# A fused decoder layer on eight cores: head pairs with row-half rope scores, a folded pooling weight, x^T loaded as such, and a new order of the stages

## The chip, the cores and the metric

One Trainium2 chip, all 8 cores, no communication between them: each core computes 4 of the 32 sequences with the same program. The time is the device time in microseconds (us) of the slowest core. Engines are named as in the profile: PE (TensorE matmul), PEld (its weight loads), DVE (VectorE), ACT (ScalarE), POOL (GpSimd), SP (SyncE, which here only issues DMAs).

## The reference

```python
h = x @ w_in                                     # 1024 -> 2368
x_q, x_kv, k_rope_raw, gate_a, u_pool, gate_b = split(h)   # 512,256,64,512,512,512
q  = rms_norm(x_q) @ w_uq                        # 4 heads of 128 (nope) + 64 (rope)
kv = rms_norm(x_kv) @ w_ukv                      # 4 heads of 128 (k nope) + 128 (v)
s  = (q_nope k_nope^T + rope(q_rope) rope(k_rope)^T) * 192**-0.5     # causal
y_a = softmax(s) @ v * silu(gate_a)
pooled = trailing mean of u_pool over 2/4/8/16 tokens, by channel group, minus u_pool
y_b = (pooled @ pool_w per group) * pool_scale * silu(gate_b)
out = layer_norm(2**0.25 * x + concat(y_a, y_b) @ w_out) * ln_g + ln_b
```

2048 tokens and 1024 channels per sequence; one rope key is shared by the four heads.

## The kernel before, in words

A core goes through its 4 sequences in 4 groups of 512 tokens each (`tg` 0 to 3), 16 groups in all. Everything is written out in one order of instructions per engine; `op` (L85) adds a semaphore wait for each reader and writer of a buffer that has not been waited for, also for a write behind a write on the same engine (PE excepted). Matmul operands are bf16, results lie in eight PSUM banks of 128x512 float32.

For one group the order is:

1. Input projection, channels on the partitions (`inproj_chunk`, L356): a chunk of 128 channels is 8 matmuls of 512 columns (L360). 4 chunks of `u` (evicted by ACT, pooling windows on DVE, L380 to L390), 4 + 4 gate chunks (Silu on ACT, L401, L405), 4 `xq` and 2 `xkv` chunks (each evicted twice by ACT: a copy and a square), 1 chunk of the rope key together with its rotated copy. Squares are summed by matmuls with ones (L420 to L429). Banks come from `ringA`, five banks in turn.
2. Queries (L486): per head 4 matmuls for the nope part and 4 for [rope; rotated rope], evicted by DVE into `qn` (L490) and `qr` (L493). `qr` has 128 rows: the rope halves multiplied by cos and sin, and `kdup` holds the rotated key twice, so one matmul over 128 rows makes the rope score. Then K (L498, evicted by DVE L501), V (L507, DVE L510), and the pooled channels times `pool_w` (L517, DVE L519).
3. Attention (L552): for head after head and key block of 128 after key block, a score tile of 128 keys x 512 queries = one nope matmul (L559) + one rope matmul (L562) + on the diagonal a mask matmul (L566); exp on ACT (L568, with a bias column) into `pT`; two steps later four matmuls of 129 columns (L537) add exp times [V, 1] into two PSUM banks. Scores take four banks in turn (`ringS`). At the end of a head DVE divides by the sum (L545, L547).
4. `emit_xT` (L337, L340): 32 PE transposes of the next group's x, which a casting DMA on POOL's queue has brought. Then 16 transposes of the attention output (L583) and the gate product (L585).
5. Output projection (L595): 8 runs of 8 matmuls; DVE adds the residual (L599) and takes statistics (L603, L606); ACT makes 1/sigma (L610 to L614); DVE normalises (L621 to L626); SP stores. These DVE steps run beside the input projection of the next group.

ACT reloads its function tables twice per group (L408, L616). The x rows for the residual come by SP's queue.

```python
ringA = [0, 1, 5, 6, 7]
ringS = [0, 1, 2, 3]
```

Of the kernel before, what the change touches and what calls it, by code (L numbers as in the profile page):

```python
# [107 lines left out]
def build_nc(nseq=NSEQ):  # L108
    nc = bass.Bass("TRN2", target_bir_lowering=False)
# [574 lines left out]
```

How the kernel before makes its waits and increments, by code:

```python
def _wait_deps(E, reads, writes):  # L57
    deps = []
    for b in reads:
        if b.w is not None:
            deps.append(b.w)
    for b in writes:
        if b.w is not None:
            deps.append(b.w)
        deps.extend(b.r.values())
    for t in deps:
        if t.eng is E and E.is_pe:
            continue
        if E.seen.get(t.key, 0) >= t.val:
            continue
        E.h.wait_ge(t.sem, t.val)
        E.seen[t.key] = t.val
# [12 lines left out]
def op(E, fn, reads=(), writes=(), inc=True):  # L85
    _wait_deps(E, reads, writes)
    ins = fn()
    if inc:
        E.n += 1
        ins.then_inc(E.sem, 1)
        tok = Tok(E.sem, E.name, E.n, E)
    else:
# [15 lines left out]
def build_nc(nseq=NSEQ):  # L108
# [514 lines left out]
                       reads=[bf(f"xres{xs}"), bf(f"mvb{xs}"), bf(f"mvc{xs}")], writes=[bf(f"xres{xs}")])  # L623
                    op(DVE, lambda xs=xs: nc.vector.tensor_tensor(out=xres[:, xs, :], in0=xres[:, xs, :], in1=lng_bc[:], op=ALU.mult),
                       reads=[bf(f"xres{xs}"), bf("consts")], writes=[bf(f"xres{xs}")])
                    op(DVE, lambda xs=xs: nc.vector.tensor_tensor(out=xres[:, xs, :], in0=xres[:, xs, :], in1=lnb_bc[:], op=ALU.add),
                       reads=[bf(f"xres{xs}"), bf("consts")], writes=[bf(f"xres{xs}")])
                    dma(SP, st_sem[xs], out[si, t0:t0 + 128, :], xres[:, xs, :], reads=[bf(f"xres{xs}")])
        while tail_pending:
            tail_pending.pop(0)()
        for xs in range(4):
            nc.sync.wait_ge(st_sem[xs].sem, st_sem[xs].n)
    return nc
```

## Time and profile before

| what | value |
|---|---|
| runs | 1595.66, 1600.43 and 1720.3 us, median 1600.43 us |
| span of the profiled execution (first to last instruction, slowest core) | 1588.4 us |
| median less that span | 12.0 us |
| spans of the eight cores | 1580.6 to 1588.4 us |
| busy share of PE, DVE, ACT, POOL | 91%, 64%, 46%, 3% |

The span is what the rows below add up to; the 12 us lie around it (start and end of the execution) and are added to every sum. The busy share of PE is a share of an average: a reported matmul lasts longer than its distance to the next one, since matmuls are pipelined, so distances between starts are used for prices.

### The profile page before, as it was taken

To read this page: it belongs to the slowest core of one execution; us is meant where nothing else is said; L and a number is where in the kernel's file an instruction comes from. 1 tells how busy PE (TensorE), PEld (TensorE's weight loads), DVE (VectorE), ACT (ScalarE), POOL (GpSimd) and SP (SyncE) were. 2 spreads that over 40 slices of the span, in tenths; PEclk is the share of its full clock that TensorE was granted. 3 is DMA by queue.
4 is the path that set the end of the run, shared out by engine and by line. 5 is a ranking of instruction groups with operands and counts; after the bars stand their busy time and mean duration, and the time that the engine had idled before them with its cause. 6 is when DMAs were issued, how large, how long until landed. Compare 5 with 4: busy or idle time off the path is not lost.

```text
span 1588.4 us, 27584 instructions; the slowest of 8 cores (1580.6 to 1588.4 us)
## 1 busy us (share of the span) xinstructions
PE 1446.7 (91%) x8992; PEld 737.5 (46%) x8992; DVE 1016.6 (64%) x1850; ACT 735.9 (46%) x1393; POOL 41.7 (3%) x81
## 2 busy tenths in 40 slices
PE   1959998999999989998998999999899899999994
PEld 1424453645544454453644445464454445445462
DVE  1288677385478767567177876738537876856717
ACT  0413543646552544543834354374565254454382
POOL 2000000000000000000000000000000000000000
PEclk9969999999999999999999999999999999999997
DMA  9923122120131312022022212213012121300201
GB/s 141 206 52 101 39 54 87 28 107 8 28 113 28 113 28 106 8 41 100 2 67 73 72 69 41 100 23 112 8 28 107 34 106 29 112 8 14 93 2 53
DMA packets 40747, 100.88 MB, mean 64 GB/s; under 512 B 6176, under 2 KB 11936, under 8 KB 40608
## 3 DMA queue, kind: packets, MB, share of 16 engines
q1 hardware_dynamic: 23968, 75.29, 13.2%
q0 software_dynamic: 16640, 23.83, 10.1%
q8 instruction: 76, 1.25, 0.3%
q14 instruction: 63, 0.52, 0.1%
HBM read 89.37 MB, written 33.55 MB: 77 GB/s over the span
## 4 chain that ended last, share of the span: by engine, by line
PE 73%; DVE 13%; issue 6%; DMA 4%; ACT 3%; DVEq 0%; SPq 0%; ACTq 0%
PE pb L360 28%; PE pb L595 13%; PE pb L537 9%; PE pb L559 7%; PE pb L562 7%; PE pb L486 4%; DVE Vaug L510 2%; DVE Kn L501 2%; DMA kdup<-pool_w 2%; DVE yT L519 2%; DVE qr L493 2%; DVE xT L340 1%; DVE qn L490 1%; PE pb L337 1%; DMA gq<-q_norm_g 1%
## 5 line engine op out<-in xcount | busy, mean ns | idle before, releaser
L360 PE MATMUL pb<-xT,w_in_bf 128*128 128x512 bf16 x2432 | 542.4, 380 | 1.0 <-DVE w_in_bf L295 1.0
L568 ACT ACTIVATE pT<-pb,smalls 128x512 bf16<-128x512 f32 (+3 forms) x640 | 372.2, 625 | 275.7 <-PE pb L562 175.8
L360 PEld LDWEIGHTS pb<-xT,w_in_bf 128*128 128x128 bf16 x2432 | 236.9, 98 | 284.1 <-issue 4.7
L559 PE MATMUL pb<-qn,Kn 128*128 128x512 bf16 (+3 forms) x640 | 230.8, 361 | 19.8 <-DVE yT L519 18.6
L537 PE MATMUL pb<-Vaug,pT 128*128 128x129 bf16 x2176 | 233.7, 223 | 11.3 <-DVE rs L545 2.7
L562 PE MATMUL pb<-qr,kdup 128*128 128x512 bf16 (+3 forms) x640 | 230.6, 360 | 0.0
L595 PE MATMUL pb<-w_out_bf,yT 128*128 128x512 bf16 x1024 | 223.6, 379 | 1.4 <-DVE yT L585 1.2
L537 PEld LDWEIGHTS pb<-Vaug,pT 128*128 128x128 bf16 x2176 | 160.6, 99 | 134.0 <-issue 49.1
L545 DVE RECIPROCAL rs<-pb 128x2 f32<-128x2 f32 x128 | 21.7, 170 | 272.5 <-PE pb L537 269.7
L595 PEld LDWEIGHTS pb<-w_out_bf,yT 128*128 128x128 bf16 x1024 | 99.0, 98 | 120.4 <-issue 2.6
L610 ACT ACTIVATE mv<-mv,smalls 128x1 f32<-128x1 f32 x64 | 19.0, 297 | 287.5 <-DVE mv L606 287.5
L486 PE MATMUL pb<-xq_bf,w_uq_bf 128*128 128x512 bf16 x512 | 116.3, 385 | 15.4 <-DVE scrX L456 14.3
L599 DVE SCALAR_TENSOR_TENSOR xres<-xres,pb 128x512 f32<-128x512 f32 x128 | 88.0, 687 | 29.8 <-PE pb L595 23.5
L603 DVE BATCH_NORM_STATS2 stats<-xres 128x6 f32<-128x512 f32 x128 | 88.8, 694 | 13.9 <-DVE xres L599 0.9
L486 PEld LDWEIGHTS pb<-xq_bf,w_uq_bf 128*128 128x128 bf16 x512 | 49.3, 99 | 74.9 <-issue 20.1
L624 DVE TENSOR_TENSOR xres<-xres,lng_bc 128x1024 f32<-128x1024 f32 x64 | 78.4, 1225 | 7.1 <-DVE xres L621 0.5
L626 DVE TENSOR_TENSOR xres<-xres,lnb_bc 128x1024 f32<-128x1024 f32 x64 | 78.4, 1225 | 6.7
L559 PEld LDWEIGHTS pb<-qn,Kn 128*128 128x128 bf16 x640 | 64.0, 100 | 35.9 <-issue 30.1
L337 PE MATMUL pb<-mats_bf,xbf 128*128 128x128 bf16 x512 | 40.5, 223 | 38.5 <-DVE xT L340 27.9
L380 DVE TENSOR_TENSOR pws<-pws 128x512 f32<-128x512 f32 (+1 forms) x96 | 66.9, 696 | 10.0
L456 DVE TENSOR_TENSOR scrX<-pb,tabT 128x512 f32<-128x512 f32 x16 | 11.1, 691 | 95.5 <-PE pb L360 95.5
L405 ACT ACTIVATE sgb<-pb 128x512 bf16<-128x512 f32 x64 | 38.3, 598 | 72.2 <-PE pb L360 72.2
(85 smaller groups left out, 1374.7 us busy)
## 6 DMA issues: line engine op xcount, KB each, us to landing
xres<-x SPq DMA_DIRECT2D x64, 512.0 KB, 5.9
out<-xres SPq DMA_DIRECT2D x64, 512.0 KB, 3.0
xbf<-x POOLq DMA_DIRECT2D x64, 256.0 KB, 6.0
w_in_bf<-w_in POOLq DMA_DIRECT2D x4, 1024.0 KB, 33.4
scrX<-positions SPq DMA_DIRECT2D x16, 256.0 KB, 3.3
w_out_bf<-w_out POOLq DMA_DIRECT2D x1, 2048.0 KB, 54.5
Vaug<-w_uq SPq DMA_DIRECT2D x1, 1536.0 KB, 17.3
Kn<-w_ukv SPq DMA_DIRECT2D x1, 1024.0 KB, 23.5
```

Of the source, the lines that this page charges most:

```text
L360: op(PE, lambda kc=kc, bi=bi: nc.tensor.matmul(banks[bi][:], lhsT=w_in_bf[:, kc, c0:c0 + 128], rhs=xT[:, kc, :], start=(kc == 0), stop=(kc ...
L380: op(DVE, lambda dst=dst, src=src, lo2=lo2, sh=sh, L=L: nc.vector.tensor_tensor(out=dst[:, lo2:L], in0=src[:, lo2:L], in1=src[:, lo2 - sh: ...
L486: op(PE, lambda kc=kc, bi=bi, h=h, c0=c0: nc.tensor.matmul(banks[bi][:], lhsT=w_uq_bf[:, kc, h, c0:c0 + 128], rhs=xq_bf[:, kc, :], start=( ...
L537: op(PE, lambda ql=ql, pb=pb, gcol=gcol: nc.tensor.matmul(banks[pb][:, gcol:gcol + 129], lhsT=pT[:, slot, ql * 128:(ql + 1) * 128], rhs=Va ...
L559: op(PE, lambda bi=bi, kb=kb, c0=c0, h=h: nc.tensor.matmul(banks[bi][:, c0:TG], lhsT=Kn[:, h, kb * 128:(kb + 1) * 128], rhs=qn[:, h, c0:TG ...
L562: op(PE, lambda bi=bi, kb=kb, c0=c0, h=h, j=j: nc.tensor.matmul(banks[bi][:, c0:TG], lhsT=kdup[:, kb * 128:(kb + 1) * 128], rhs=qr[:, h, c ...
L568: op(ACT, lambda bi=bi, slot=slot, c0=c0: nc.scalar.activation(out=pT[:, slot, c0:TG], in_=banks[bi][:, c0:TG], func=AF.Exp, bias=zero_col ...
L595: op(PE, lambda c=c, bi=bi, half=half, tt=tt: nc.tensor.matmul(banks[bi][:], lhsT=yT[:, c, tt * 128:(tt + 1) * 128], rhs=w_out_bf[:, c, ha ...
L599: op(DVE, lambda bi=bi, half=half, xs=xs: nc.vector.scalar_tensor_tensor(out=xres[:, xs, half * 512:(half + 1) * 512], in0=xres[:, xs, hal ...
L603: op(DVE, lambda half=half, xs=xs: nc.vector.bn_stats(out=stats[:, xs, half * 6:(half + 1) * 6], in_=xres[:, xs, half * 512:(half + 1) * 5 ...
L624: op(DVE, lambda xs=xs: nc.vector.tensor_tensor(out=xres[:, xs, :], in0=xres[:, xs, :], in1=lng_bc[:], op=ALU.mult), reads=[bf(f"xres{xs}" ...
L626: op(DVE, lambda xs=xs: nc.vector.tensor_tensor(out=xres[:, xs, :], in0=xres[:, xs, :], in1=lnb_bc[:], op=ALU.add), reads=[bf(f"xres{xs}") ...
```

## The change

Work that goes or moves:

- x^T comes from the host in that layout (`x_t`, one casting DMA of 2 MB per group on POOL's queue, two buffers), so the 32 transposes and their eviction go.
- `pool_w` is multiplied into the `u` columns of `w_in` once (`fold_u`, in group 0), so L517 and L519 go; `window` writes the gated result itself. `ubuf` has two slots for the four channel groups.
- Queries: the rope parts of all heads are two chunks (4 matmuls each). DVE makes cos and sin products and eight sums of 32 partitions each, so that `qr` has a head pair's two heads on rows 0 to 63 and 64 to 127.
- Attention goes by head pairs: per key block two nope matmuls, then two rope matmuls over 64 rows each. Scores have three banks in turn, two per step. The mask matmul is replaced by an `affine_select` on POOL after exp. exp has no bias column.
- V is evicted by ACT. The normalisation is an ACT step and two POOL steps per 128 tokens instead of three on DVE.
- Order: `g_phase(i)` (gates, rope key, queries, transposes of the previous attention output), the whole of group i's attention, then `b_units(i)`: `u` and windows of group i, `xq`, `xkv`, K and V of group i + 1 and the output projection of group i - 1. The first number of each entry is not used.
- `b_units` has two banks in turn, `g_phase` five. Weights come in host layouts with long rows; the first group's `xkv`, `xq`, K, V come ahead of the loop.

```diff
+RING_B = [6, 7]
+RING_G = [6, 7, 0, 1, 2]
+PVB = [3, 4, 5]
...
+def unit_qrope(ring):
+    bis = []
+    for t in range(2):
+        bi = next_bank(ring)
+        bis.append(bi)
+        for kc in range(4):
+            mm(bi, banks[bi][:], w_uqr_bf[:, kc, t, :], xq_bf[:, kc, :], kc == 0, kc == 3, XQ + [bf("w_uq")], kc == 3)
+    for t in range(2):
+        tt(cs[:, t, :], cs[:, t, :], rinvq[:], ALU.mult, ...)
+    a, b = bis
+    for k, (src, t) in enumerate(((a, 0), (b, 1), (a, 1), (b, 0))):
+        tt(scr[:, k, 0:TG], banks[src][:], cs[:, t, :], ALU.mult, ...)
+    for h in range(4):
+        p, r = divmod(h, 2)
+        for t in range(2):
+            tt(qr[64 * r + 32 * t:64 * r + 32 * t + 32, p, :], scr[32 * h:32 * h + 32, 2 * t, 0:TG],
+               scr[32 * h:32 * h + 32, 2 * t + 1, 0:TG], ..., [bf(f"qr{p}")])
...
+def ln_apply(i, t):
+    act(xres[:, t, :], xres[:, t, :], AF.Identity, ..., scale=rstd[:, t:t + 1], bias=nmr[:, t:t + 1])
+    tt(xres[:, t, :], xres[:, t, :], lng_bc[:], ALU.mult, ..., E=POOL)
+    tt(xres[:, t, :], xres[:, t, :], lnb_bc[:], ALU.add, ..., E=POOL)
+    dma(SP, d_st[t], out[si, t0:t0 + 128, :], xres[:, t, :], reads=[X])
...
+def step(p, kb):
+    for hh in range(2):
+        sb_.append(state["s"] % 3)
+        state["s"] += 1
+        slots.append(state["pt"] % 6)
+        state["pt"] += 1
+    for hh in range(2):
+        mm(sb_[hh], banks[sb_[hh]][:, c0:TG], Kn[:, h, ksl], qn[:, h, c0:TG], True, False, ..., False)
+    for hh in range(2):
+        r = slice(64 * hh, 64 * hh + 64)
+        mm(sb_[hh], banks[sb_[hh]][:, c0:TG], kdup[r, ksl], qr[r, p, c0:TG], False, True, ..., hh == 1)
+    for hh in range(2):
+        act(pT[:, slots[hh], c0:TG], banks[sb_[hh]][:, c0:TG], AF.Exp, ..., scale=SCALE)
+        if j >= 0:
+            op(POOL, lambda ap=ap: nc.gpsimd.affine_select(out=ap, in_=ap, ...), reads=[P], writes=[P])
+    pend.append((p, kb, slots))
...
+            step(p, kb)
+            if len(pend) > 2:
+                pv(*pend.pop(0))
...
+def g_phase(i):
+    act(smalls[:, 4:5], smalls[:, 2:3], AF.Silu, ...)
+    for t in range(2):
+        act(cs[:, t, :], cs[:, t, :], AF.Sin, ...)
+    for c in range(4):
+        unit_gate(i, C_GB, sgb, "sgb", c, R)
+    unit_kr(i, R)
+    unit_qrope(R)
+    for h in range(4):
+        unit_qn(h, R)
+    if i > 0:
+        unit_oT(0, R)
+        unit_oT(1, R)
+        load_res(i - 1)
+    for c in range(4):
+        unit_gate(i, C_GA, sga, "sga", c, R)
+    act(smalls[:, 5:6], smalls[:, 0:1], AF.Ln, ...)
...
+# b_units(i): u0 u1 window0 u2 window1 u3, xq0 window2 xq1 xq2 window3 xq3 (of i + 1), ssq(4),
+#   xkv0 xkv1, ssq(2), col, table(i + 1), load_x(i + 2), then for i > 0 eight unit_out(i - 1) and ln_stat,
+#   then four times: unit_k, unit_v (of i + 1), ln_apply(i - 1)
+for i in range(NT):
+    g_phase(i)
+    for _, f in attn_steps(i):
+        f()
+    for _, f in b_units(i):
+        f()
```

In the last group `b_units` is the output projection of group 14, `u` and the windows; the output projection of group 15 follows with its normalisation tile by tile.

## Rows read from the trace of the kernel before

**Rows 1.** The page, section 1: busy us and share of each engine.
```profile
PE 1446.7 (91%) x8992; PEld 737.5 (46%) x8992; DVE 1016.6 (64%) x1850; ACT 735.9 (46%) x1393; POOL 41.7 (3%) x81
```
**Rows 2.** The page, section 4: the chain that ended last, by engine.
```profile
PE 73%; DVE 13%; issue 6%; DMA 4%; ACT 3%; DVEq 0%; SPq 0%; ACTq 0%
```
**Rows 3.** The chain in order of time: start us, length us, what.
```profile
122.76 13.97 PE pb L595 x64
...
225.02 20.73 PE pb L360 x96
...
500.89 13.97 PE pb L595 x64
...
881.15 13.92 PE pb L595 x64
```
**Rows 4.** Timeline of PE in attention, full clock: start us, us, line, shape.
```profile
1139.82 0.38 PE L559 MATMUL pb<-qn,Kn 128*128 128x512 bf16 x1
...
1140.25 0.39 PE L537 MATMUL pb<-Vaug,pT 128*128 128x129 bf16 x4
1140.48 0.38 PE L559 MATMUL pb<-qn,Kn 128*128 128x512 bf16 x1
```
**Rows 5.** Timeline at an attention's start: last score matmul, exp, first value matmuls.
```profile
1244.21 0.22 PE L566 MATMUL pb<-mats_bf 128*128 128x128 bf16 x1
...
1244.53 1.56 ACT L568 ACTIVATE pT<-pb,smalls 128x512 bf16<-128x512 f32 x3 [12.29 <-PE pb L566]
...
1245.36 0.65 PE L537 MATMUL pb<-Vaug,pT 128*128 128x129 bf16 x4
```
**Rows 6.** Groups of instructions by line and shape, ACT: busy us, mean ns.
```profile
L568 ACT ACTIVATE pT<-pb,smalls 128x512 bf16<-128x512 f32 x448 | 293.7, 689 | 266.7 <-PE pb L562 175.8 <-PE pb L566 70.9 <-PE pb L537 16.0
...
L401 ACT ACTIVATE sga<-pb 128x512 bf16<-128x512 f32 x64 | 38.3, 598 | 72.1 <-PE pb L360 72.1
...
L568 ACT ACTIVATE pT<-pb,smalls 128x128 bf16<-128x128 f32 x64 | 23.6, 369 | 5.5 <-PE pb L566 4.5
...
L616 ACT ACT_TABLE_LOAD x16 | 20.5, 1283 | 0.3
```
**Rows 7.** Timeline of ACT, two evictions of one bank.
```profile
1106.20 0.58 ACT L437 ACTIVATE xq_bf<-pb 128x512 bf16<-128x512 f32 x1
1106.67 0.59 ACT L441 ACTIVATE sq_bf<-pb 128x512 bf16<-128x512 f32 x1
```
**Rows 8.** Groups of instructions by line and shape, DVE: busy us, mean ns.
```profile
L599 DVE SCALAR_TENSOR_TENSOR xres<-xres,pb 128x512 f32<-128x512 f32 x128 | 88.0, 687 | 29.8 <-PE pb L595 23.5 <-DVE stats L603 0.5
L626 DVE TENSOR_TENSOR xres<-xres,lnb_bc 128x1024 f32<-128x1024 f32 x64 | 78.4, 1225 | 6.7
...
L459 DVE TENSOR_TENSOR kdup<-scrX,tabu 64x512 bf16<-64x512 f32 x16 | 10.9, 683 | 1.7
```
**Rows 9.** Timeline of DVE: ops with (L380) and without a wait for the one before.
```profile
79.57 0.69 DVE L380 TENSOR_TENSOR pws<-ubuf 128x514 f32<-128x514 f32 x1
80.37 0.69 DVE L380 TENSOR_TENSOR pws<-pws 128x512 f32<-128x512 f32 x1
...
1120.59 0.68 DVE L490 TENSOR_TENSOR qn<-pb,rinvq 128x512 bf16<-128x512 f32 x1
1121.19 0.68 DVE L493 TENSOR_TENSOR qr<-pb,tabT 128x512 bf16<-128x512 f32 x1
```
**Rows 10.** Timeline of PE and a table by stretch (PE, PEld, DVE, ACT, POOL, PEclk, DMA) behind a wait.
```profile
1133.80 0.59 PE L559 MATMUL pb<-qn,Kn 128*128 128x512 bf16 x1 [2.46 <-DVE yT L519]
...
1133.80:1138.90 5.10, 5.10 (x19) 2.30 (x20) 3.63 (x7) 2.76 (x4) 0.00 (x0) 0.50 0.00 0
```
**Rows 11.** Groups of instructions, POOL: the two longer memsets.
```profile
L311 POOL MEMSET Vaug<- 128x64 bf16 x1 | 0.4, 383 | 30.3 <-DVE w_uq_bf L308 30.3
L213 POOL MEMSET ubuf<- 128x64 f32 x1 | 0.2, 151 | 0.0
```
**Rows 12.** The page, section 2: GB/s moved, 40 slices of 39.7 us.
```profile
GB/s 141 206 52 101 39 54 87 28 107 8 28 113 28 113 28 106 8 41 100 2 67 73 72 69 41 100 23 112 8 28 107 34 106 29 112 8 14 93 2 53
```

More of the change, by code:

```diff
@@ L630, in build_nc, with mm, act @@
-        while tail_pending:
-            tail_pending.pop(0)()
-        for xs in range(4):
-            nc.sync.wait_ge(st_sem[xs].sem, st_sem[xs].n)
+        def mm(bi, out_ap, lhsT, rhs, start, stop, reads, inc, **kw):
+            op(PE, lambda: nc.tensor.matmul(out_ap, lhsT=lhsT, rhs=rhs, start=start, stop=stop, **kw),
+               reads=reads, writes=[bbuf[bi]], inc=inc)
+        def act(out_ap, in_ap, func, reads, writes, **kw):
+            op(ACT, lambda: nc.scalar.activation(out=out_ap, in_=in_ap, func=func, **kw), reads=reads, writes=writes)
@@ new lines, in unit_col @@
+        def unit_col(ring):
+            bi = next_bank(ring)
+            for c in range(2):
+                for t in range(4):
+                    mm(bi, banks[bi][:, t:t + 1], sq_bf[:, c, t * 128:(t + 1) * 128], ones[:, 0:1], c == 0 and t == 0, c == 1,
+                       [bf(f"sq{c}"), bf("mats")], c == 1 and t == 3, skip_group_check=True)
+            act(rinvcol[:], banks[bi][:, 0:4], AF.Ln, [bbuf[bi], bf("smalls")], [bf("rinvcol")], bias=eps_rms, scale=1.0 / 256)
+            act(rinvcol[:], rinvcol[:], AF.Exp, [bf("rinvcol")], [bf("rinvcol")], scale=-0.5)
@@ new lines, in evict_pv @@
+        def evict_pv(p, b):
+            slots = ((0, 1, 2), (3, 4, 5), (6, 7))[b]
+            n = len(slots)
+            bi = PVB[b]
+            v = banks[bi][:, 0:129 * n].rearrange("p (s c) -> p s c", s=n)
+            r0 = p * 8 + slots[0]
+            R = bf(f"rs{p}_{b}")
+            op(DVE, lambda: nc.vector.reciprocal(out=rs[:, r0:r0 + n], in_=v[:, :, 128]), reads=[bbuf[bi]], writes=[R])
+            k = 0
+            while k < n:
+                hh, q0 = divmod(slots[k], 4)
+                m = min(4 - q0, n - k)
+                h = 2 * p + hh
+                tt(po[:, q0:q0 + m, h * 128:(h + 1) * 128], v[:, k:k + m, 0:128],
+                   rs[:, r0 + k:r0 + k + m].unsqueeze(2).to_broadcast([128, m, 128]), ALU.mult,
+                   [bbuf[bi], R], [bf(f"po{q}") for q in range(q0, q0 + m)])
+                k += m
@@ new lines, in build_nc @@
+        for c in range(2):
+            unit_xkv(0, c, RING_G)
+        unit_ssq(2, rinvkv, "rinvkv", RING_G)
+        unit_col(RING_G)
+        for c in range(4):
+            unit_xq(0, c, RING_G)
+        unit_ssq(4, rinvq, "rinvq", RING_G)
+        for h in range(4):
+            unit_k(0, h, RING_G)
+            unit_v(0, h, RING_G)
+        dma(POOL, dsem("wut1"), stg_wut[1], w_ut[:, 2:4, :], writes=[bf("yTb1")])
+        load_x(1)
+        dma(POOL, dsem("w_out"), w_out_bf[:], w_out, writes=[bf("w_out")])
@@ new lines, in build_nc @@
+        dma(SP, dsem("lng"), lng_bc[:], ln_g[0:1, :].broadcast_to([128, 1024]), writes=[bf("lng")])
+        dma(SP, dsem("lnb"), lnb_bc[:], ln_b[0:1, :].broadcast_to([128, 1024]), writes=[bf("lnb")])
+        for i in range(NT):
[4 more added lines that the diff above has]
+                f()
+        last = NT - 1
+        unit_oT(0, RING_G)
+        unit_oT(1, RING_G)
+        for t in range(4):
+            for half in range(2):
+                unit_out(last, t, half, RING_G)
+            ln_stat([t])
+            ln_apply(last, t)
@@ L634, in build_nc @@
+        for t in range(4):
+            nc.sync.wait_ge(d_st[t].sem, d_st[t].n)
     return nc
```

798 lines of the change are left out of this document (376 added, 422 removed).

## The prediction

> **What bounds the kernel now.** I read the page's busy shares first, then the chain of waits, then PE's timeline over one group. PE is busy 91% of the 1588.4 us span and carries 73% of the chain, DVE 13% [rows 1, 2]. The reader should see PE streaming almost without a break: 96 projection matmuls follow each other in 20.73 us, 0.216 us each [rows 3]; in attention, from one nope score matmul to the next, 0.66 us pass [rows 4], which is 2 x 0.216 plus four value matmuls of about 0.0575. PE never waits for exp there, since it has four score banks for one tile at a time. The exception is a run of DVE evictions ahead of some attentions: PE stood 2.46 us and then ran at a granted clock of 0.50, the 1.2 GHz level, for 5.1 us [rows 10]. One sequence, output projection of its first group to that of the next sequence's first, takes 881.15 - 500.89 = 380.3 us [rows 3]. So the kernel is bound by PE's own streams, and an edit that shortens them pays only if PE doesn't begin to wait. That is the question for the new order, which puts each kind of work in a block of its own.
>
> **What PE loses in work.** Per group: 8 query matmuls (32 become 24) and 4 of `pool_w`, 12 x 0.216 = 2.6 us; 32 transposes, about 2.4 us at the 0.0575-0.08 us of short matmuls; the mask matmuls, 16 x 0.0575 = 0.9 us; and one rope matmul in four of a pair's score matmuls if the two row halves run side by side. A full pair step is then 3 x 0.216 + 8 x 0.0575 = 1.11 us of streams instead of 1.32.
>
> **Attention: what PE gains in waits.** There are 8(tg + 1) pair steps per group: 80 per sequence, 32 of them on the diagonal, 48 full. With three banks for two tiles per step, the second nope matmul of a step writes the bank that the first exp of the step before reads, and the rope matmuls and both exps stand behind it. This is a loop: nope 0.216; rope to the end of its result 0.38, as a 512-column matmul is reported [rows 4]; 0.10 to exp (matmul ends 1244.43, exp starts 1244.53 [rows 5]); exp; 0.14 back (exp ends 1244.53 + 0.69 = 1245.22, value matmul 1245.36 [rows 5, 6]). The old exp takes 0.689 with its bias column; Silu, same shape without a column, 0.598 [rows 6]. exp without one is not in the trace: bounds 0.598 and 0.689, I take 0.60, the nearest row. Sum 1.43 us per full step. That exceeds PE's 1.11 and ACT's two exps (0.47 apart at the least, 1106.20 to 1106.67 [rows 7]), so the loop decides and PE stands 0.3 us per step. On the diagonal each 128 columns less take 0.054 off either matmul and (0.689 - 0.369)/3 = 0.107 off exp [rows 6]: 1.43, 1.22, 1.00, 0.79, together 4.44 per head pair. Before the first exp ACT finishes the last gate (0.17 drain, 0.10, 0.6), loads its table (1.28 [rows 6]) and runs a dummy: 2.4 us after PE's last gate matmul. Behind the last exp come its mask and the last value matmuls, 1.1 us. An attention so takes 2 x (4tg x 1.43 + 4.44) - 0.8 + 3.5 = 11.6 + 11.4tg us: 11.6, 23.0, 34.5, 45.9, 115 per sequence.
>
> The mask on POOL stands in no row. POOL wrote 64 contiguous floats in 0.151 and 64 strided bf16 in 0.383 us [rows 11]; 128 elements scale to 0.30 and 0.77. I take 0.30, since the tile is contiguous: two per step, 0.6, lie under the diagonal loop's mean of 1.11. At 0.77 POOL would set the pace: (1.54 - 1.11) x 8 x 16 = +55 us, the upper end; below nothing isn't possible, the mask matmul is already taken off.
>
> **`g_phase`.** 96 matmuls and 16 transposes are 21.7 us of streams. But DVE is in order, and its queue is rope key, query rope, query evictions. The rope key's result is there at 40 x 0.216 + 0.27 = 8.9 us. From there: two products, sum and copy 2.4; cos and sin times 1/rms 1.3; four products 2.4 (0.60 apart [rows 9]); eight sums into `qr`, each a writer behind a writer of the same buffer, which costs 0.80 apart as in L380 [rows 9], though only 32 partitions wide (64 partitions took 0.683 [rows 8], no less than 128): 6.3; first `qn` eviction 0.7. That ends at 22.0 us. PE is through with its queries and first transposes at 16; the second transposes need the bank of that first `qn`, five turns back: PE stands 6 us. Then 0.5 of transposes and 32 gate matmuls, 6.9. A wait of 2.46 us was followed by 5.1 us at half clock [rows 10], so I add 2.5. `g_phase`: 32 us.
>
> **`b_units`.** Two banks in turn, evicted in 0.17 + 0.10 + 0.6 + 0.14, 1.0 us (1.5 where ACT reads twice), against 1.73 for the other chunk: mostly hidden. Not hidden: `u3` must wait for window 1 to free the slot (0.5); the sums of squares for the last square (0.8 and 1.3), the first output matmuls for the bank of an Ln (0.9) and DVE, which comes from 16.6 us of windows and 6.3 us of table (0.6). 18.9 us of streams and these are 23; eight output runs 13.8. On DVE an output run costs 0.69 + 0.1 + 0.69 = 1.5 [rows 8], under 1.73. Then K and V: their evictions stand behind `ln_stat` on ACT and DVE, 3.0 us behind the last output matmul, and afterwards ACT puts a 1.1 us normalisation between the V evictions; 3.5 us of streams take 7.9. `b_units`: 45 us, 36 of them streams.
>
> **Off the path.** The 2 MB x^T DMA replaces four of 512 KB in the same queue, two groups ahead; its wait for free `xT` and POOL's for its slots are over a group early. The residual loads stand in SP's queue behind the stores, which wait for POOL, and are needed an attention later. Eight POOL steps of the normalisation have no row: from DVE's 1.225 [rows 8] to 64-element memsets scaled, 2.4 or 6.1 [rows 11], 10 to 49 us per group, beside 36 us until the next attention; I take 2.4, hidden. At 49, the masks of a diagonal-only group (one in four) start 13 us late: +50.
>
> **Start and end.** Before: first output projection at 122.8 [rows 3]. After: gates of group 0 need 12.3 MB; the first slices moved 141 and 206 GB/s [rows 12], 60 us at the second, 72 at both in turn; with four chunks and an attention 79 to 91, I take 84. At the end the windows of group 15 come behind an output projection on DVE, and the last output needs them: 33 + 14 + 13 = 60 us.
>
> **Sum.** 84 + first `b_units` 34 (no output runs, but 5 of folding) + 15 attentions 448 + 15 `g_phase` 480 + 14 `b_units` 630 + end 60 = 1736; with the 12 us by which the median stands above the profiled span, 1748 us. A sequence comes to 4 x 77 + 115 = 423 instead of 380.
>
> **Rivals.**
> (a) The row halves run one behind the other. No row shows a matmul over 64 rows. Price: 0.216 x 192 full steps + 0.135 x 128 diagonal ones = 59: 1807 us. For it: every matmul in the trace starts a full stream after the one before; against: nothing shared, different rows and banks. The Trainium skill, TensorEngine Tiling (Array Packing), Key Properties, says that tiles work in parallel, but also that changing the tiling mode drains the engine; here twice per step. No run here shows it yet. One drain, 0.38 - 0.216 = 0.16, would lie on the loop: 320 x 0.16 = 52, 1800 us.
> (b) POOL's normalisation holds up DVE. Its eight steps reach to about 15 us into `g_phase`, where DVE sums the rope key, copies it and takes cos and sin. If each of two such ops waits out a POOL step of 2.4, less what is over already, DVE's chain ends 4.3 later: x 15 = 65, 1813 us. For it: the chain already sets the end; against: the trace has never both at work. The Trainium skill, SBUF - State Buffer, section "SBUF: two separate sides", calls the port pair of both an exclusive lock for the whole instruction; no row shows it.
> (c) The other side: bank releases bind less than I count and PE's streams set the end. I count waits of 9 in `b_units`, 10 in `g_phase`, 10 in attention, 29 per group, some 450 in all. Without any the time is 1300; with half, 1523, faster; it is not slower from the point where a third of them goes. For it: before, PE hides nearly all; against: three banks, in-order DVE, all from rows.
>
> **How the numbers follow.** Forecast 1748, chance 0.50; its own range 1680 to 1800 (exp at 0.689: +28; no cold clock: -37; start +-7). (a) 0.13, (b) 0.18, (c) 0.12, between forecast and before 0.07. Range 1620 to 1840, leaving out most of (c). Two per cent, about what a measurement of this kernel can tell from no change, is 1568 to 1632: faster 0.10, same 0.07, slower 0.83.
>
> **What would show it.** In the new profile: exps of a step 1.43 apart from the next step's, PE waiting for ACT at the second nope matmul, PE busy near 75%; PE waiting for DVE some 6 us at the second transposes of each `g_phase`, a clock of 0.50 behind it; about 3 us at K. Wrong: pair steps at 1.1, or 1.65 (then (a)), or DVE sums far over 0.69 us while POOL works (then (b)).

## The result and the profile after

The changed kernel takes 1915.39 us (median), the kernel before 1600.43: a ratio of 1.2005 with an interval of [1.1958, 1.2051]. The ratio leaves out executions in which the cores of one die show a lower granted clock (0.80 instead of 0.90 in one of 2017.93 us), so it is not the quotient of the two medians. The kernel is slower, as forecast, but by 315 us instead of 148: the forecast was 1748, its range 1620 to 1840. The profiled execution has a span of 1906.4 us (before: 1588.4).

The page of the changed kernel, section 1 (busy us and share of each engine):
```profile
PE 1470.4 (77%) x7920; PEld 662.7 (35%) x8064; DVE 915.3 (48%) x1566; ACT 756.1 (40%) x1383; POOL 393.4 (21%) x417
```
The list of cores, the slowest one (span, mean granted clock):
```profile
core 2: 1906.4 us, clock 0.901
```
Against [rows 1, 2] PE has 928 weight loads fewer (8064 for 8992) and falls from 91% to 77% busy, near the 75% forecast. Yet its busy time rose from 1446.7 to 1470.4 us, as the clock fell: at a mean of 0.901 some (1 - 0.901) x 2 x 1906 = 377 us were spent at the lower level, against about 79 before (mean 0.975). With the same matmuls and a clock of 0.977, e9 below has PE busy for 1367.3 us. PE's idle time rose from 142 to 436 us.

Who was waited for shows where. The waits of PE, changed kernel (total us, times, longest):
```profile
PE pb L274 <- DVE scr L282: 77.8, 16, 6.5
PE pb L411 <- DVE qn L282: 73.7, 15, 5.9
PE pb L274 <- ACT pT L278: 60.1, 112, 1.8
PE pb L274 <- DVE Kn L282: 42.6, 31, 3.7
...
PE pb L274 <- DVE yTa L282: 21.1, 1, 21.1
```
The first two stand in each `g_phase`, at the last of the queries' units, which needs the bank of a rope product, and at the second transposes; the third is the score loop, the fourth K, the last stands once, at the end. The forecast had the mechanisms of all but the first: it let PE stand once in a `g_phase`, at the second transposes.

By stages of the whole execution, cut at PE's first matmul of each kind: the first attention ends at 102.5 us (forecast 84); the first `b_units` takes 41.0 (34); 15 attentions 510 (448); 15 `g_phase` 530 (480); 14 `b_units` 638 (630); from the last attention to the end 84.6 (60). Together 1906 instead of 1736. So the 14 `b_units` came out nearly right, and three terms were too small: attention by 62, `g_phase` by 50, the two ends and the first `b_units` by 50 in all.

A table by stretch of one group (second of a sequence; per engine busy us, then PEclk, DMA share, GB/s): `b_units`, `g_phase`, then of `g_phase` the stretch from the end of its first wait to the end of its second and the stretch from there to its end, then attention. Forecast were 45 for `b_units`, 32 for `g_phase` and 23 for attention.
```profile
1007.36:1054.00 46.64, 40.18 (x172) 16.54 (x177) 34.77 (x68) 17.24 (x30) 4.57 (x3) 0.93 0.14 29
1054.00:1089.66 35.66, 24.96 (x111) 11.55 (x112) 19.51 (x25) 8.45 (x14) 14.94 (x7) 0.81 0.34 118
1072.91:1080.25 7.34, 2.72 (x12) 1.38 (x13) 6.65 (x11) 0.00 (x0) 0.00 (x0) 0.50 0.89 280
1080.25:1089.66 9.41, 9.19 (x39) 4.38 (x41) 2.84 (x5) 1.79 (x3) 0.00 (x0) 0.78 0.00 0
1089.66:1116.22 26.56, 21.50 (x168) 10.83 (x170) 2.78 (x10) 16.77 (x35) 4.55 (x16) 0.94 0.01 2
```
Once PE had stood, its clock was at the 1.2 GHz level (0.50) until the second wait ended, and for some of the time behind it (0.78).

**The score loop.** Timeline of PE, then of ACT, in that attention:
```profile
1108.08 0.88 PE L274 MATMUL pb<-qn,Kn 128*128 128x512 bf16 x2
1108.88 0.39 PE L274 MATMUL pb<-qr,kdup 64*128 64x512 bf16 x2
1109.21 0.63 PE L274 MATMUL pb<-Vaug,pT 128*128 128x129 bf16 x8
1109.67 0.87 PE L274 MATMUL pb<-qn,Kn 128*128 128x512 bf16 x2
...
1109.43 1.09 ACT L278 ACTIVATE pT<-pb 128x512 bf16<-128x512 f32 x2 [0.51 <-PE pb L274]
1111.03 1.08 ACT L278 ACTIVATE pT<-pb 128x512 bf16<-128x512 f32 x2 [0.51 <-PE pb L274]
1112.52 0.87 ACT L278 ACTIVATE pT<-pb 128x384 bf16<-128x384 f32 x2 [0.41 <-PE pb L274]
1113.79 0.66 ACT L278 ACTIVATE pT<-pb 128x256 bf16<-128x256 f32 x2 [0.41 <-PE pb L274]
1114.86 0.45 ACT L278 ACTIVATE pT<-pb 128x128 bf16<-128x128 f32 x2 [0.41 <-PE pb L274]
```
A full pair step takes 1109.67 - 1108.08 = 1.59 us, exp to exp 1111.03 - 1109.43 = 1.60; forecast 1.43. The two nope matmuls stretch over 0.80 to the halves: the second waits for an exp. From the halves to the value matmuls 0.33 pass. Were the halves one behind the other, two streams of 0.216 would stand there, and they last 0.39 together, as one matmul does; so they do run side by side, but something of 0.1 comes on top. About as much comes on top ahead of them: the second nope matmul ends at 1108.96 and so starts at about 1108.58, 0.30 before the halves. And from the end of the halves (1109.27) to the exp (1109.43) it is 0.16, where the forecast had 0.10 from [rows 5]. On the diagonal the exps come 1.49, 1.27 and 1.07 behind the step before; the forecast had 1.22, 1.00 and 0.79, as it counted for each step its own exp, while the loop holds the wider exp of the step before.

**`g_phase`.** Timeline of DVE, then of POOL, then of PE, in the stretch from 1054.00:
```profile
1062.97 1.41 DVE L282 TENSOR_TENSOR scr<-pb,cs 64x512 f32<-64x512 f32 x2 [8.60 <-PE pb L274]
1064.48 2.69 DVE L282 TENSOR_TENSOR kdup<-scr 64x512 bf16<-64x512 f32 x1
1067.27 2.25 DVE L296 COPY kdup<-kdup 64x512 bf16<-64x512 bf16 x1
1069.55 1.29 DVE L282 TENSOR_TENSOR cs<-cs,rinvq 128x512 f32<-128x512 f32 x2
1070.88 2.48 DVE L282 TENSOR_TENSOR scr<-pb,cs 128x512 f32<-128x512 f32 x4
1073.28 6.11 DVE L282 TENSOR_TENSOR qr<-scr 32x512 bf16<-32x512 f32 x8
1079.42 2.48 DVE L282 TENSOR_TENSOR qn<-pb,rinvq 128x512 bf16<-128x512 f32 x4
...
1064.28 2.35 POOL L282 TENSOR_TENSOR xres<-xres,lng_bc 128x1024 f32<-128x1024 f32 x1
1066.77 2.60 POOL L282 TENSOR_TENSOR xres<-xres,lnb_bc 128x1024 f32<-128x1024 f32 x1
...
1072.91 1.87 PE L274 MATMUL pb<-xq_bf,w_uqn_bf 128*128 128x512 bf16 x4 [5.80 <-DVE scr L282]
1074.57 1.06 PE L411 MATMUL pb<-mats_bf,po 128*128 128x128 bf16 x8
1080.25 1.01 PE L411 MATMUL pb<-mats_bf,po 128*128 128x128 bf16 x8 [4.63 <-DVE qn L282]
```
The chain is the forecast one (products, sum, copy, cos and sin, four products, eight sums of 6.11 against 6.3, evictions), with one exception: the sum and the copy of the rope key take 2.69 and 2.25 us, and each ends close behind one of POOL's normalisation steps (1067.17 behind 1066.63, 1069.52 behind 1069.37). [Rows 8] had 0.683 for that sum.

### The profile page after: what moved, and what is told of

The parts are those of the page before. It is cut to its first block, busy times and chain, and to the rows that moved or that the text cites. A ratio compares the mean times of both kernels' runs of the same rounds, so it can differ in the third digit from the quotient of the medians.

```text
span 1906.4 us, 25037 instructions; the slowest of 8 cores (1901.6 to 1906.4 us)
## 1 busy us (share of the span) xinstructions
PE 1470.4 (77%) x7920; PEld 662.7 (35%) x8064; DVE 915.3 (48%) x1566; ACT 756.1 (40%) x1383; POOL 393.4 (21%) x417
## 4 chain that ended last, share of the span: by engine, by line
PE 58%; DVE 17%; issue 12%; ACT 9%; DMA 2%; POOL 1%; DVEq 1%; ACTq 0%; POOLq 0%
PE pb L274 58%; DVE qr L282 4%; ACT pT L278 4%; DVE scr L282 2%; DMA w_in_bf<-w_kr 2%; DVE kdup L282 2%; DVE qn L282 1%; DVE cs L282 1%; DVE stats L455 1%; DVE xres L292 1%; DVE Kn L282 1%; ACT sq_bf L278 1%; POOL xres L282 1%; DVE scr L292 1%; ACT xres L278 1%
## 5 line engine op out<-in xcount | busy, mean ns | idle before, releaser
L278 ACT ACTIVATE pT<-pb 128x512 bf16<-128x512 f32 (+3 forms) x640 | 306.0, 530 | 170.1 <-PE pb L274 168.5
L282 POOL TENSOR_TENSOR xres<-xres,lng_bc 128x1024 f32<-128x1024 f32 x64 | 151.1, 2361 | 515.5 <-ACT xres L278 515.5
L549 POOL TENSOR_SCALAR_AFFINE_SELECT pT<-pT 128x128 bf16<-128x128 bf16 x256 | 72.7, 292 | 822.3 <-ACT pT L278 819.5
L274 PE MATMUL pb<-w_out_bf,yTa 128*128 128x512 bf16 x497 | 135.4, 395 | 32.6 <-DVE yTa L282 21.1
L282 POOL TENSOR_TENSOR xres<-xres,lnb_bc 128x1024 f32<-128x1024 f32 x64 | 154.4, 2413 | 9.2 <-POOL xres L282 0.2
L274 PE MATMUL pb<-w_out_bf,yTb 128*128 128x512 bf16 x498 | 137.0, 393 | 1.4 <-issue 0.9
L282 DVE TENSOR_TENSOR scr<-pb,cs 128x512 f32<-128x512 f32 (+1 forms) x96 | 61.7, 684 | 150.5 <-PE pb L274 149.5
L274 PE MATMUL pb<-xq_bf,w_uqn_bf 128*128 128x512 bf16 x256 | 69.7, 421 | 77.8 <-DVE scr L282 77.8
L274 PE MATMUL pb<-qr,kdup 64*128 64x512 bf16 (+3 forms) x640 | 119.7, 371 | 0.0
L282 DVE TENSOR_TENSOR qr<-scr 32x512 bf16<-32x512 f32 x128 | 87.2, 682 | 10.5
```

Of the source, the lines that this page charges most:

```text
L274: op(PE, lambda: nc.tensor.matmul(out_ap, lhsT=lhsT, rhs=rhs, start=start, stop=stop, **kw), reads=reads, writes=[bbuf[bi]], inc=inc)
L278: op(ACT, lambda: nc.scalar.activation(out=out_ap, in_=in_ap, func=func, **kw), reads=reads, writes=writes)
L282: op(E, lambda: E.h.tensor_tensor(out=out_ap, in0=a, in1=b, op=alu), reads=reads, writes=writes)
L549: op(POOL, lambda ap=ap: nc.gpsimd.affine_select(out=ap, in_=ap, pattern=[[1, 128]], compare_op=ALU.is_ge, fill=fill0, base=0, channel_mul ...
```

## The experiments

Ratios are to the kernel before, which ran on the same chip beside each; its median there was 1588 to 1600 us. So what an edit wins is given by the ratios, times about 1590 us, where the times come from different chips. Spans are of the profiled execution. The code of the edits is shortened; `...` stands for lines or arguments left out.

| kernel | span us | ratio | interval |
|---|---|---|---|
| changed | 1906.4 | 1.2005 | 1.1958 to 1.2051 |
| e1 interleave | 1754.0 | 1.1063 | 1.1037 to 1.1088 |
| e2 five banks | 1805.7 | 1.1390 | 1.1364 to 1.1416 |
| e3 queries first | 1763.7 | 1.1121 | 1.1099 to 1.1143 |
| e4 no gain | 1830.9 | 1.1568 | 1.1528 to 1.1607 |
| e5 full rows | 1927.6 | 1.2112 | 1.2050 to 1.2174 |
| e6 full rows, five banks | 1794.0 | 1.1322 | 1.1281 to 1.1364 |
| e7 normalisation on DVE | 1840.6 | 1.1633 | 1.1579 to 1.1688 |
| e9 block order, mended | 1578.9 | 0.9950 | 0.9900 to 0.9999 |
| c1 = e1 + e3 | 1611.0 | 1.0177 | 1.0113 to 1.0241 |
| c2 = c1 + K, V between | 1672.2 | 1.0477 | 1.0432 to 1.0523 |
| c3 = c1 + DVE normalisation | 1571.9 | 0.9872 | 0.9823 to 0.9921 |
| c4 = c2 + DVE normalisation | 1561.3 | 0.9838 | 0.9801 to 0.9875 |
| c5 = c4 + ends | 1546.6 | 0.9746 | 0.9668 to 0.9823 |

**e2: is it the score loop?** Banks 6 and 7 lie idle during attention.
```
+        RING_S = [0, 1, 2, 6, 7]
...
-                    sb_.append(state["s"] % 3)
+                    sb_.append(RING_S[state["s"] % 5])
```


> Block order as in the changed kernel, but the score tiles go round five banks (6 and 7 are idle during attention) instead of three. Theory 'score loop': the second nope matmul of a step no longer waits for the first exp of the step before, and a full pair step falls from 1.60 to what PE's streams and the two changes of tiling make, 1.11 + 2 x 0.10 = 1.31; 48 full steps x 0.29 and 32 diagonal ones at about 0.2 are 20 us per sequence, about 80 in all: 1835 us. Rival 'ACT sets the pace' (two exps of 0.594 one behind the other, 1.2 or more with their gaps): the step stays at 1.5 or more and the time within 2% of the changed kernel.

Measured: 1806.92 us. Timeline of PE, then ACT, in a full pair step of e2:
```profile
833.39 0.59 PE L275 MATMUL pb<-qn,Kn 128*128 128x512 bf16 x2
833.92 0.39 PE L275 MATMUL pb<-qr,kdup 64*128 64x512 bf16 x2
834.24 0.63 PE L275 MATMUL pb<-Vaug,pT 128*128 128x129 bf16 x8
834.71 0.59 PE L275 MATMUL pb<-qn,Kn 128*128 128x512 bf16 x2
...
833.15 1.08 ACT L279 ACTIVATE pT<-pb 128x512 bf16<-128x512 f32 x2 [0.23 <-PE pb L275]
834.47 1.09 ACT L279 ACTIVATE pT<-pb 128x512 bf16<-128x512 f32 x2 [0.23 <-PE pb L275]
```
The step is 1.32, as expected from streams and tiling changes, and ACT still stands 0.23 per step, so ACT isn't the pace. The four attentions of a sequence fell from 131 to 103 us, the time by 98 us by the ratios (108 between the medians) instead of 80: on the diagonal the loop had cost more than I allowed. The loop over three banks is shown. The mean clock is 0.904 (some 347 us at the lower level for 377), so this wait did little to it. With the wait gone the tiling change is bare: 833.39 to 833.92 is 0.53 for two nope streams of 0.216, and 833.92 to 834.24 is 0.32 for one stream of 0.216: 0.10 more at either change.

**e5 and e6: do the row halves pay?** Each head's `qr` has its 64 rows and zeros in the others, and the rope matmul takes all 128 rows, so the tiling never changes. e5 has three score banks, e6 five.
```
-                    r = slice(64 * hh, 64 * hh + 64)
-                    mm(..., kdup[r, ksl], qr[r, p, c0:TG], ...)
+                    mm(..., kdup[:, ksl], qr[:, 2 * p + hh, c0:TG], ...)
```


> The changed kernel with rope scores over all 128 rows: each head's qr has its 64 rows and zeros in the other half, so the two rope matmuls of a step use the same rows and run one behind the other, and the tiling never changes; three score banks as in the changed kernel. Theory 'the row halves save a stream but each change of tiling costs about 0.10': a full pair step goes from 1.60 (0.31 + 0.32 for the halves) to 2 x 0.216 for the ropes, then 0.38 + 0.10 + 0.59 + 0.14 in the loop = 1.65, about 12 us longer in all: 1915 to 1930 us. If instead the halves' gain were real and the 0.10 lay somewhere else, 0.216 x 192 + 0.135 x 128 = 59 us come on top: 1970.

> The same full-row rope scores, with five score banks, so that PE's streams and not the loop set the step; to be held against the five-bank kernel with row halves (1807 us, a full step of 1.31). Streams without any change of tiling: 4 x 0.216 + 8 x 0.0575 = 1.32. Theory 'the tiling changes eat what the halves save': 1.32, within 10 us of 1807. Theory 'halves pay': 1.11 + 0.2 was something else, and this kernel is 30 us or more slower than 1807; if they cost more than they save, it is faster.

Measured: e5 is 0.9% above the changed kernel by the ratios (1.2112 to 1.2005, intervals that just touch), 17 us, the small loss of the first theory and far from the 59 of the second. e6 took 1797.93 us against 1806.92 for e2 (1.1322 and 1.1390, intervals that just touch). Timeline of PE in a full step of e6:
```profile
1250.36 0.59 PE L276 MATMUL pb<-qn,Kn 128*128 128x512 bf16 x2
1250.79 0.59 PE L276 MATMUL pb<-qr,kdup 128*128 128x512 bf16 x2
1251.22 0.62 PE L276 MATMUL pb<-Vaug,pT 128*128 128x129 bf16 x8
1251.68 0.59 PE L276 MATMUL pb<-qn,Kn 128*128 128x512 bf16 x2
```
Nope and ropes take 0.43 + 0.43 = 0.86 here and 0.53 + 0.32 = 0.85 in e2; the step is 1.32 in both. The half-row form saves one stream of 0.216 and pays two tiling changes for it, so the first part of the change gives nothing on PE. On the diagonal it loses: there the stream that is saved gets shorter, and the steps come 1.16, 1.00 and 0.84 us behind the one before in e2, but 1.11, 0.89 and 0.68 in e6.

**e3: DVE's order.** Queries before ropes; the eight sums into `qr` behind the transposes' evictions.
```
             unit_kr(i, R)
-            unit_qrope(R)
             for h in range(4):
                 unit_qn(h, R)
+            unit_qrope(R)
             if i > 0:
                 ...
+            unit_qsum()
```


> In g_phase the four query units come ahead of the rope units, and the eight sums into qr are issued behind the evictions of the transposes instead of ahead of the qn evictions. Theory 'DVE's order makes PE wait and the wait costs the clock': the waits of about 5.8 and 4.6 us per group at the second transposes go, and most of the 14 us at half clock with them; 10 to 14 us per group x 15 or 16: 1690 to 1765 us. Rival 'the DVE chain is what counts, not its order': the sums are then late at the first rope matmul of attention, at most 4 us per group are won: 1855 or more.

Measured: 1764.31 us; `g_phase` 26.0 us on average instead of 35.3, so 9 us in each of 15, and 141 us in all by the ratios. Timeline of PE in a `g_phase` of e3:
```profile
975.12 3.62 PE L274 MATMUL pb<-xq_bf,w_uqn_bf 128*128 128x512 bf16 x16
978.57 1.03 PE L274 MATMUL pb<-xq_bf,w_uqr_bf 128*128 128x512 bf16 x4
982.75 1.02 PE L274 MATMUL pb<-xq_bf,w_uqr_bf 128*128 128x512 bf16 x4 [3.15 <-DVE qn L282]
```
Two waits, 10.4 us together, have become one of 3.15, and the clock stays up: the whole kernel's mean went from 0.901 to 0.93 or more on every core. The DVE work is unchanged; its order was the cost, and the clock that fell with the waits. What is left (DVE's qn) stands behind the slow rope-key sum and copy.

**e4: POOL beside DVE.** The two POOL steps per tile taken out.
```
-            tt(xres[:, t, :], xres[:, t, :], lng_bc[:], ALU.mult, ..., E=POOL)
-            tt(xres[:, t, :], xres[:, t, :], lnb_bc[:], ALU.add, ..., E=POOL)
```


> Leaves out the gain and the bias of the layer normalisation (the two POOL steps of each token tile); all else stays. Theory 'POOL holds up DVE': the sum and the copy of the rope key fall from 1.84 and 2.00 us on average to 0.69 and 0.29, 2.9 us per group on the chain that sets the end of g_phase x 15 = 43, and the windows of the last group fall from 2.6 to 0.69 each, 10 to 20 us: 1850 to 1865 us. Rival 'they would be slow anyway' or are hidden: the two operations keep their length, or the time stays within 15 us of the changed kernel.

Measured: 1836.56 us, a little faster than expected. The tile view (min/median/max ns, first and last start) of the rope key and of K in the changed kernel:
```profile
L282 DVE TENSOR_TENSOR kdup<-scr x16: 683/1962/2862, 69.7 to 1746.0; 64x512 bf16<-64x512 f32 x16
L296 DVE COPY kdup<-kdup x16: 287/2246/2254, 70.5 to 1747.5; 64x512 bf16<-64x512 bf16 x16
...
L282 DVE TENSOR_TENSOR Kn<-pb,rinvkv x64: 678/692/693, 55.4 to 1733.7; 128x512 bf16<-128x512 f32 x64
```
and of the rope key in e4:
```profile
L282 DVE TENSOR_TENSOR kdup<-scr x16: 683/683/685, 67.1 to 1694.6; 64x512 bf16<-64x512 f32 x16
L296 DVE COPY kdup<-kdup x16: 287/288/289, 67.9 to 1695.4; 64x512 bf16<-64x512 bf16 x16
```
Without POOL's steps no sum and no copy is slow. `g_phase` is 32.1 us on average, the 32 of the forecast, and 3.3 less than with POOL's steps. From the last attention to the end it is 63.5 us instead of 84.6, with a wait for `yTa` of 8.9 instead of 21.1; the steps that are left out are part of that. So this is rival (b), and its size in `g_phase` was near: 3.3 us per group for 4.3.

**e7: the same, with the work kept.** Two DVE steps per tile in place of one on ACT and two on POOL, behind all K evictions.
```
-            act(xres, xres, AF.Identity, scale=rstd, bias=nmr)
-            tt(xres, xres, lng_bc, ALU.mult, E=POOL)
-            tt(xres, xres, lnb_bc, ALU.add, E=POOL)
+            stt(xres, xres, mean, lng_bc, ALU.subtract, ALU.mult)
+            stt(xres, xres, rstd, lnb_bc, ALU.mult, ALU.add)
```


> The changed kernel in its block order, with the whole normalisation as two DVE steps per token tile, (x - mean) x gain and x 1/sigma + bias, issued behind the K evictions, in place of one ACT and two POOL steps. Theory 'POOL's two-input steps hold DVE': DVE gets 8 x about 1.25 = 10 us of work more per group, yet the time falls: the sum and copy of the rope key go back to 0.68 and 0.29 (about 3 us per group, less some 1 that the new steps reach into g_phase), ACT's normalisation no longer stands between the V evictions (2 us per group), and the end loses 15: 1915 - 30 - 30 - 15 = 1840 us. Rival 'DVE is the engine short of time': DVE's 10 us more per group stand in g_phase's chain and the kernel is slower than 1915.

Measured: 1848.12 us, close to the 1840 expected. DVE is busy for 1007 us instead of 915 and the kernel is 3% faster (1.1633 for 1.2005). The rope key's steps are back at 683 and 288 ns.

**e1, c1, c2, c3, c4: filling the waits.** e1 issues the units of `b_units` between the attention steps, by their weights; K, V and the normalisation stay behind.
```
-            for _, f in attn_steps(i): f()
-            for _, f in b_units(i): f()
+            for c, f in attn_steps(i):
+                f(); ca += c
+                while k < len(L) and cl + L[k][0] / 2 <= ca / ta * tl:
+                    cl += L[k][0]; L[k][1](); k += 1
+            for _, f in L[k:] + K: f()
```


> Only the order of issue changes: the units that project and output for the neighbour groups go between the attention steps of the same group, in proportion to their weights; the four K and V units and the normalisations of the group before stay behind the last attention step. Theory 'the block order is the cost': PE has work of another kind while the score loop and the evictions run. Attention stands 131 us per sequence in the changed kernel for about 91 us of streams and mode changes, so some 40 us per sequence are to be filled, plus about 4 us of the waits in each b_units: 56 x 4 = 224, so about 1690 us, and down to 1600 if the granted clock recovers too (380 us at 0.50 after, 82 before). Rival 'in-order engines give it back' (the copies and squares stand between exps in ACT's queue and the two banks of the units are late): less than 60 us are won, 1855 or more.

Measured: 1755.86 us, in between: by the ratios 150 won instead of 224 (159 between the medians). PE's waits for exps fell from 60 to 18.5 us, those in `g_phase` (73.6 and 71.7) stayed, and with them the clock, 0.908. c1 puts e3 on top:

> Units between attention steps (1756 us) and the query units ahead of the rope units in g_phase (1764 us) together. Theory 'two separate losses': g_phase falls from 35.3 to about 25 in each of 15 groups as it did in the block order, 1756 - 150 = 1605 us. Rival 'the same lost time counted twice' (DVE, or the clock, is what both free): 1680 or more.

Measured: 1618.07 us, near the sum: e3's edit wins 0.089 of the kernel before on top of e1 and 0.088 by itself, so the two losses were separate. c2 lets K and V go between the steps too:
```
+            if i % NTG != NTG - 1:
+                L, K = L + [u for u in K if u[0] > 0], [u for u in K if u[0] == 0]
```


> As the kernel with both, and the K and V units too go between the attention steps in the 12 groups whose successor belongs to the same sequence (their slots aren't read by the running attention); only the normalisation stays behind. In the interleaved kernel 10 to 15 us per group pass behind the last score matmul, for 3.5 us of K and V streams. Theory 'K's evictions behind DVE's queue are the wait there': about 6 us less in each of the 12, 72 us below the kernel with both, some 1535 us, below the 1588 of the kernel before on this chip. Rival 'the wait only moves' (exps and evictions between them): less than 20 us below the kernel with both.

Measured: 1663.91 us, a miss: 46 us slower than c1. Behind attention only 3 to 8 us were left, as meant, but `g_phase` rose from 26 to 32 us: the K and V block had been the cover under which POOL did most of its normalisation. To tell this from a cost of the interleaving itself, c3 and c4 have c1 and c2 with the normalisation of e7:

> The kernel with interleaved units and query units first (1618 us), with the normalisation as two DVE steps per tile behind the K evictions. Theory 'POOL's two-input steps hold DVE': g_phase's waits for the query evictions (39 us in all) mostly go, and the tail behind the last matmul is shorter: 1618 - 40 - 5 = 1570 us, below the kernel before on this chip (about 1590). Rival 'DVE is the engine short of time': 1618 or more.

> The kernel with the K and V units interleaved as well (1664 us), with the normalisation on DVE. That kernel was slower than its forerunner although the work behind attention fell from 12 to 3 us per group, because POOL's normalisation, with less in front of g_phase, reached into it for longer: g_phase rose from 26 to 32 us. Theory 'it was POOL': with the normalisation on DVE g_phase is 26 us or less again and the gain behind attention stays: 1520 to 1550 us. Rival 'K and V between the steps are dear in themselves' (score banks and accumulators wait for a busier DVE): it stays behind the kernel without, at 1600 or more.

Measured: c3 1569.89 us, as expected. c4 1562.22: `g_phase` is back at 25, which settles c2 in favour of POOL; but it gains only 8 us on c3, which the intervals don't tell from nothing, where 20 to 50 were expected. A new wait stands in the waits of PE in c4:
```profile
PE pb L274 <- DVE rs L489: 24.1, 21, 3.3
```
By line and shape 18.1 of it are value matmuls, which wait for accumulators whose eviction stands in DVE's queue; that DVE, 64% busy by now, is late because of the output and window steps ahead of it, was not tried by itself.

**e9: does the block order cost anything beyond these waits?** e2, e3 and e7 together, in the changed kernel's order.

> Block order kept, with the three waits mended at once: five score banks (alone 1807 us), query units first (alone 1764), normalisation on DVE (alone 1848). Theory 'the block order costs only through these waits and the clock that falls with them': the gains add up, 1915 - 108 - 151 - 67 = 1589 us, about the kernel before. Rival 'the block order costs by itself' (nothing is there to fill what remains, and the half clock returns): 1640 or more.

Measured: 1587.15 us, 0.9950 of the kernel before, and a clock of 0.977. By the ratios the three edits win 0.062, 0.088 and 0.037 alone, 0.187 in all, and 0.206 here; that the expected 1589 is met to 2 us is luck in part, as its gains were taken between medians of different chips. So the rival is out: the whole excess over the kernel before is the three waits and the clock that fell with them. That doesn't make the order free. PE has 928 weight loads fewer than in the kernel before and the time is the same: `b_units` still takes 44 us for 36 of streams, PE idles 212 us where it was 142 before, and with the units between the attention steps c4, on three score banks, is a little faster (0.9838). No run tries the other parts of the change (the folded weight, x^T loaded as such, V on ACT) by themselves.

**c5: the ends.** In the changed kernel, timeline of PE at the start and at the end, then of DVE at the same places:
```profile
33.30 5.22 PE L274 MATMUL pb<-xT,w_in_bf 128*128 128x512 bf16 x16 [33.30 <-DMA w_in_bf<-w_xkv]
...
1873.19 1.48 PE L274 MATMUL pb<-w_out_bf,yTa 128*128 128x512 bf16 x3 [21.11 <-DVE yTa L282]
...
47.34 0.23 DVE L287 TENSOR_SCALAR w_in_bf<-w_in_bf 128x256 bf16<-128x256 bf16 x1 [33.95 <-DMA w_in_bf<-w_kr]
...
1845.17 2.71 DVE L282 TENSOR_TENSOR scr<-ubuf 128x512 f32<-128x512 f32 x1
```
DVE stands at a copy of `w_kr` until 47.34 with the K scaling behind it; at the end window steps of 2.6 to 2.7 us, again beside POOL, hold `yTa`. c5 (from c4) moves that copy and the scaling of the query weights behind the first K and V, the loads of the staged `w_ukv` and `w_uq` from SP's queue into POOL's (behind `w_xq` and `w_gb`), and in the last group the windows ahead of the output units.
```
-        ts(w_in_bf[..C_KR + 64..], ...); cp(w_in_bf[..C_KR + 96..], ...)
...
+        ts(w_in_bf[..C_KR + 64..], ...); cp(w_in_bf[..C_KR + 96..], ...)
         dma(POOL, dsem("wut1"), ...)
```


> The kernel with K and V interleaved and the normalisation on DVE (1562 us), with its two ends changed: at the start DVE's two copies for the rotated rope key, which wait for w_kr until 47.4 us and hold the K scaling behind them, go behind the first K and V units, as does the scaling of the query weights, whose load moves into POOL's queue behind the first needed ones; in the last group the two last windows go ahead of the output units of the group before. Theory 'the ends lose to in-order queues': the first g_phase starts 5 to 12 us earlier than at 59.0, and the wait of 9.1 for yTa at the end goes with the half clock behind it, 10 us: 1540 to 1547 us. Rival 'the start is bound by the bytes of the weights': the first g_phase waits for its gates instead, and only the end's 10 us come, 1552.

Measured: 1548.33 us, 14 less than c4, the best version: 0.9746 of the kernel before (0.9668 to 0.9823). The start gave all of it. The timeline of PE, then of DVE, in c5:
```profile
24.13 5.03 PE L274 MATMUL pb<-xT,w_in_bf 128*128 128x512 bf16 x16 [24.13 <-DMA w_in_bf<-w_xkv]
...
1514.54 1.49 PE L274 MATMUL pb<-w_out_bf,yTa 128*128 128x512 bf16 x3 [10.79 <-DVE yTa L282]
...
1510.75 1.28 DVE L292 SCALAR_TENSOR_TENSOR xres<-xres,mv,lng_bc 128x1024 f32<-128x1024 f32 x1
1513.34 1.28 DVE L282 TENSOR_TENSOR yTa<-pb,sga 128x1024 bf16<-128x1024 bf16 x2
```
The first matmul starts at 24.13 instead of 32.1 (c4), and the first `g_phase` 15 us earlier, at 43.8 instead of 58.8; the order of DVE's steps and the queue of the loads were not tried apart. At the end the wait for `yTa` is 10.79 after 9.1: the windows are out of its way, and eight normalisation steps of the group before, 10.4 us, have taken their place. That half of the expectation was wrong; an order without either ahead of `yTa` was not tried.

## Why the prediction was wrong in size

- **Direction and mechanism: right.** Blocks of one kind of work make PE wait for the score loop, for DVE's order and at K, and 14 `b_units` came out at 638 for 630. One wait was not named, the 5.80 us at the queries' last unit; by the timeline it adds nothing of its own, as the wait at the second transposes ends later.
- **Attention, "Sum 1.43 us per full step": 1.60.** Three sizes failed here. The forecast named the tiling change in rival (a) (one on the loop, 52 us) and put it at nothing in its own sum; each change cost 0.10 (e2), and one lies on the loop. From the end of the matmul to exp it is 0.16 for 0.10. And a diagonal step waits for the wider exp of the step before. That makes 0.17 us in 192 full steps and about 0.25 in 120 diagonal ones, the 62 us. In the changed kernel the halves ran side by side, which the forecast had right. The Trainium skill, TensorEngine Tiling (Array Packing), Key Properties, says both things, that tiles work in parallel and that a change of mode drains the engine. The trace agrees with both: two halves last 0.39 us together, and a change costs 0.10.
- **"exp ... I take 0.60": right,** 0.594 per exp; so were POOL's mask (0.292 for 0.30) and its normalisation step (2.36 and 2.41 for 2.4).
- **`g_phase`: 32 us forecast, 35.3 measured on average.** In the group shown the second wait ends at 26.25 us instead of 22.0. These 4 are POOL's hold on DVE, rival (b), and e4 gives the forecast's 32 without it. The price of the clock ("I add 2.5") was about right: behind that wait 9.41 us pass for 7.4 of streams, 2.0 more. The clock was at the lower level for longer than the 5.1 us of [rows 10], but 7.34 us of it lie ahead of the end of the second wait, where DVE sets the pace. The Trainium skill, SBUF — State Buffer, section "SBUF: two separate sides", says that the shared ports are locked for a whole instruction, and by a DVE step only if it has two SBUF inputs or runs in a fast mode with both ports. The trace agrees: sums from SBUF and the bf16 copy waited, while evictions from PSUM (K, at most 693 ns) and the two products at 1062.97 did not. The runs show that POOL's two steps are the cause (e4, e7); that it is the ports is the page's reason, which no run tests by itself.
- **Start 84, end 60: 102.5 and 84.6.** The forecast let the bytes of the weights set the start and put 19 us behind them, four chunks and an attention. The last gate weights had landed at 53.5 us; but the first `g_phase` began at 58.0, behind K and V, took 30.1 and its attention 14.5. c5 shows that DVE's queue behind `w_kr` and the order of the loads together cost 15 us. At the end seven steps on DVE in the last windows took 16.7 us beside POOL where they take 3.9 alone: rival (b) once more, at a place where its price did not count it.
- **The step that failed most is the "Sum", by way of "How the numbers follow".** The tiling change on the loop and POOL's hold on DVE stand in the sum at nothing, because the forecast, (a) and (b) were set against each other as if one of them came true. They are terms at different places and add: 1748 + 52 (a, one change per step) + 65 (b) is 1865, above the range. The runs showed 62 us in attention and 50 in `g_phase` in their place, and 50 more at the start, in the first `b_units` and at the end. That 1865 and these 50 make 1915 is luck in part: the 52 stand for 62 with three causes, the 65 for 50.
- **Rival (c)** (waits bind less): no. In the group shown the waits that were counted for `b_units` ahead of K took 0.41, 0.68, 1.11, 0.75 and 0.58 us, for 0.5, 0.8, 1.3, 0.9 and 0.6.

## What to carry to other kernels

Before rivals are given chances, ask which of them exclude each other: costs at different places add, and the forecast is then their sum with a chance for each. Four score banks were enough for one tile per step; three banks for two tiles per step made a loop of 1.60 us, five did not (1.32). Compare banks with what is in flight, and give idle banks to it. Close such a loop with the steps that really stand in it: on the diagonal that was the exp of the step before. An engine that is "free" (POOL here) isn't when its steps hold up those of an engine on the path: moving its work onto the busier DVE made the kernel 3% faster.

## What the runs showed of the hardware that was not expected

- A change between 128-row and 64-row matmuls costs about 0.10 us on PE, and two of them eat the whole stream that two 64-row matmuls save: 0.85 against 0.86 us per step (e2, e6). The price does not fall with the columns: in e2 it is 0.10 and 0.11 at 512 columns and the same at 128.
- A DVE copy of 0.29 us took 2.25 beside POOL's two-input steps, and a copy of 16 columns in the last windows up to 2.3 (0.17 alone): the price is what is left of POOL's step, not a share of DVE's own.
- Behind a wait of 5.8 us PE had a clock of 0.50 over 7.34 us, most of which was the next wait, and of 0.78 over the 9.41 us behind it; only the latter cost time, 2.0 us. The forecast had taken one stretch of 5.1 us at 0.50 from [rows 10], at a price of 2.5.
